# Second tile of x loaded between the halves of the first weight pair, its norm sums ahead of the first tile's second chunk

**Profile.** How to read it: one execution, slowest core, us unless ns; L and a number is a source line. 1 busy time by engine, 2 the same in 40 slices (tenths; PEclk the granted TensorE clock), 3 DMA queues, 4 the chain that set the end, 5 groups by cost and what they waited for, 6 DMA issues and landing times.

```text
span 2364.9 us, 33575 instructions; the slowest of 8 cores (2360.3 to 2364.9 us)
## 1 busy us (share of the span) xinstructions
PE 2332.5 (99%) x14179; PEld 1292.2 (55%) x14179; DVE 936.9 (40%) x1613; ACT 577.1 (24%) x1027; POOL 446.6 (19%) x448
## 2 busy tenths in 40 slices
PE   7999999999999999999999999999999999999997
PEld 3555555555445555555555555555555555555554
DVE  3342232473577242232452323225655634224226
ACT  4301101342476101101331010114322420110124
POOL 2200000340575000000330000004200610000015
PEclk9999999999999999999999999999999999999999
DMA  9243323347403242322242234221423144224214
GB/s 200 45 54 36 45 27 36 37 59 173 80 2 36 28 54 36 45 27 37 37 50 32 36 39 51 36 36 19 56 36 38 19 55 51 29 36 50 34 25 144
DMA packets 189238, 116.43 MB, mean 49 GB/s; under 512 B 12320, under 2 KB 186560, under 8 KB 189088
## 3 DMA queue, kind: packets, MB, share of 16 engines
q0 software_dynamic: 170048, 90.66, 30.1%
q1 hardware_dynamic: 18496, 22.78, 3.2%
q10 hardware_dynamic: 544, 0.85, 0.1%
HBM read 183.29 MB, written 14.88 MB: 84 GB/s over the span
## 4 chain that ended last, share of the span: by engine, by line
PE 94%; DVE 2%; DMA 2%; ACT 1%; POOL 0%; issue 0%; SPq 0%; DVEq 0%; POOLq 0%; ACTq 0%
PE ps L646 25%; PE ps L640 25%; PE ps L685 24%; PE ps L1173 7%; PE ps L1000 2%; PE ps L812 2%; PE ps L806 2%; PE ps L1303 2%; PE ps L1058 2%; DVE arena L510 2%; DMA arena<-xT 1%; DMA vb<-arena 0%; DVE arena L688 0%; PE ps L904 0%; DMA arena<-vb 0%
## 5 line engine op out<-in xcount | busy, mean ns | idle before, releaser
L640 PE MATMUL ps<-arena 128*128 128x412 bf16 (+1 forms) x3520 | 689.2, 338 | 4.2 <-DVE arena L510 4.0
L646 PE MATMUL ps<-arena 128*128 128x412 bf16 (+1 forms) x3520 | 686.1, 338 | 0.1
L657 DVE TENSOR_TENSOR arena<-arena,ps 128x412 bf16<-128x412 f32 (+1 forms) x440 | 256.5, 583 | 924.9 <-ACT arena L655 924.7
L685 PE MATMUL ps<-arena 128*128 128x412 bf16 (+1 forms) x3520 | 618.8, 338 | 0.0
L655 ACT ACTIVATE arena<-ps 128x412 f32<-128x412 f32 (+1 forms) x440 | 226.1, 514 | 1349.0 <-PE ps L646 1343.4
L640 PEld LDWEIGHTS ps<-arena 128*128 128x128 bf16 x3520 | 343.6, 98 | 278.7 <-DVE arena L510 9.5
L646 PEld LDWEIGHTS ps<-arena 128*128 128x128 bf16 x3520 | 344.2, 98 | 270.0 <-issue 0.4
L685 PEld LDWEIGHTS ps<-arena 128*128 128x128 bf16 x3520 | 343.6, 98 | 270.5
L688 DVE SCALAR_TENSOR_TENSOR arena<-ps,arena 128x412 f32<-128x412 f32 (+1 forms) x480 | 280.2, 585 | 242.8 <-PE ps L685 242.5
L441 POOL TENSOR_TENSOR arena<-arena 128x412 f32<-128x412 f32 (+3 forms) x222 | 236.3, 1065 | 187.2 <-ACT arena L429 168.9
L510 DVE SCALAR_TENSOR_TENSOR arena<-arena,ps 128x412 bf16<-128x412 f32 (+3 forms) x280 | 169.8, 635 | 86.9 <-ACT ps L503 86.9
(11 more groups left out here) (83 smaller groups left out, 798.3 us busy)
## 6 DMA issues: line engine op xcount, KB each, us to landing
arena<-ffn_w_gate POOLq DMA_DIRECT2D x43, 512.0 KB, 7.6
arena<-ffn_w_up POOLq DMA_DIRECT2D x43, 512.0 KB, 9.3
arena<-ffn_w_down POOLq DMA_DIRECT2D x32, 512.0 KB, 8.6
yT<-arena SPq DMA_DIRECT2D x16, 412.0 KB, 3.9
arena<-ffn_w_down POOLq DMA_DIRECT2D x16, 384.0 KB, 7.0
arena<-a_w_pw POOLq DMA_DIRECT2D x12, 512.0 KB, 12.6
arena<-b_w_in POOLq DMA_DIRECT2D x12, 512.0 KB, 8.6
vb<-arena SPq DMA_DIRECT2D x8, 512.0 KB, 5.2
```

The lines of the kernel that those rows point to most:

```text
L640: P.emit("pe", (lambda e, k=k, jj=jj, t0=t0, w=w, bg=bg, wgv=wgv: e.matmul(psum[:, bg, 0:w], wgv[:, k, jj * 128:(jj + 1) * 128], XN[:, k, ...
L646: pk = P.emit("pe", (lambda e, k=k, jj=jj, t0=t0, w=w, bu=bu, wuv=wuv: e.matmul(psum[:, bu, 0:w], wuv[:, k, jj * 128:(jj + 1) * 128], XN[: ...
L657: dd = P.emit("dve", (lambda e, s=s, w=w, bu=bu, hj=hj, t0=t0: e.tensor_tensor(out=HB[:, hj, t0:t0 + w], in0=ST[:, s, 0:w], in1=psum[:, bu ...
L685: pk = P.emit("pe", (lambda e, jj=jj, mm=mm, t0=t0, w=w, b=b, wdv=wdv, n=n: e.matmul(psum[:, b, 0:w], wdv[:, jj, mm * 128:(mm + 1) * 128], ...
```

**Old kernel.**

| what | value |
|---|---|
| median of 3 runs | 2365.48 us (2364.87 to 2365.59) |
| the profiled execution's own time | 2366.46 us |
| span of its slowest core | 2364.9 us (cores: 2360.3 to 2364.9) |
| TensorE matmul busy | 2332.5 us, 99% of the span |
| VectorE, ScalarE, GpSimd busy | 936.9, 577.1, 446.6 us |
| granted TensorE clock, 20 to 25, 25 to 30, 30 to 35, 35 to 40 us | 1.00, 0.69, 0.63, 1.00 of full |
| TensorE matmul busy in 0 to 100 us | 84.37 us |
| DMA busy share in the first 1/40 of the span | 0.9 or more |

**Reference program.**

```python
def rms_norm(x, g):
    y = x * lax.rsqrt(jnp.mean(x * x, axis=-1, keepdims=True) + RMS_EPS)
    return y * g

def swiglu(x, w_gate, w_up, w_down):
    return (jax.nn.silu(x @ w_gate) * (x @ w_up)) @ w_down

x = x + 0.5 * swiglu(rms_norm(x, ffn1_norm[i]), ffn1_w_gate[i], ffn1_w_up[i], ffn1_w_down[i])
x = x + Mixer(rms_norm(x, mix_norm[i]))
x = x + 0.5 * swiglu(rms_norm(x, ffn2_norm[i]), ffn2_w_gate[i], ffn2_w_up[i], ffn2_w_down[i])
```

**Patch.** The two loads of tile 1 of x are issued between the first and the second halves of the first two weight units; before, they were issued behind all four halves. In `start_group` the sums and the norm of tile 1 now stand between the first chunk's products and the second chunk's products of tile 0, with 8 warm-up products ahead of them and 6 behind them; before, both chunks' products came first, and 10 warm-up products stood behind the sums. At step 15 of the group 8 norm multiplies are emitted in place of 4.

```diff
         def first_pair(self, gate):
             for half in range(2):
+                if half:
+                    load_x(1, "pool")
                 for v in range(2):
...
             W.first_pair(ld_x[0, 0])
         elif ti < 4:
             W.topup(limit=2 * ti)
-        load_x(ti, "pool")
+        if ti > 1:
+            load_x(ti, "pool")
...
         norm_in(0, (5, 2, 2, 6))
         nrm.pieces_sq(1)
         acquire(0)
-        waiting = [products(hj, 0) for hj in (0, 1)]
-        norm_in(1, (0, 10))
+        waiting = [products(0, 0)]
+        warm_up(8)
+        norm_in(1, (0, 6))
+        waiting.append(products(1, 0))
         for it in waiting:
             gate(*it)
...
-            pump(4)
+            pump(8 if i == 15 else 4)
             if i in sums:
                 queue_norm(nrm, sums[i])
```

**Estimate beforehand.** The prediction took the start's chain through the second tile of x as the bound, TensorE being busy after about 100 us. Gains of 4.5 and 0.49 us, less about 1 for the clock, were put as 2365.5 - 4.3 = 2361.2 us, range 2358.6 to 2364.6.

**After the run.** The edit hardly moved the run time (-0.23%).

| | before | after |
|---|---|---|
| median of 16 runs, us | 2365.81 | 2360.15 |
| ratio after to before (95% interval) | | 0.9977 (0.9969 to 0.9986) |
| profiled execution: own time, span of the slowest core, us | 2366.46, 2364.9 | 2359.45, 2357.9 |
| spans of the eight cores, lowest and median, us | 2360.3, 2361.45 | 2355.5, 2356.4 |

The kernel became faster by 0.23%, some 5.4 us (3.3 to 7.3 by the interval). The ratio leaves out the runs in which a group of cores ran at a lower clock.

The account below looks back on a forecast made before the run.

Parts of the forecast that it names:

- the second halves held the queue for 4 to 5 us: Start, load queue: second weight halves delay the second tile by 4 to 5 us; moved, it lands near 23.5 us.
- the multiplies would start at 27.5 to 28 us: Start, second tile's norm: its multiplies begin near 27.5 to 28 us instead of 32.44.
- the second tile's product would come 4.5 us sooner: Start, TensorE: second tile's product 4.5 us sooner, the second chunk, 2.8 us, filling time spent on warm-up products.
- the third tile's landing would cap the gain: Start, third tile's load: keeps its queue place, lands near 38 to 41 us, capping the gain at about 4.5 us.
- the eight multiplies in one batch give 0.49 us: Fifth tile: one batch takes 0.49 us of a gate multiply out of the way, 5 us gain in all.
- a fallen clock in the gaps: Start, new gaps before the second chunk: a drop of the clock would take back about 1 us.
- the way to the other side: Start: second halves land after 32 us, second chunk waits at lowered clock; 2 us more, 2367.5 us; slower given 0.09.

**Why the prediction was right, and where its terms were off.**

The main cause of the 5.4 us: the second tile of x lands some 5 us sooner (its last square starts at 22.1 us in the median of the cores, 27.1 before), because it no longer queues behind two weight halves, and the sums stand ahead of the products that need those halves. The start of the tile's norm multiplies shows it: 30.91 us before and 26.05 us after in the median of the cores, 4.86 us sooner. Neither part does it alone. With the loads moved alone the ratio to the kernel before was 1.0003 (0.9993 to 1.0012): TensorE waited 4.86 us for the second gate half, and the sums stood behind it. With the order changed alone it was 1.0000 (0.9990 to 1.0011): that square started at 28.0 us in the median, no sooner than before.

Point by point:

- That the second halves held the queue for 4 to 5 us and the multiplies would start at 27.5 to 28 us: right in kind, a little too careful. They started at 26.81 us on the slowest core, 26.05 in the median. The second halves, forecast near 28 us, landed at 26.5 and 28.8.
- That the second tile's product would come 4.5 us sooner and the third tile's landing would cap the gain at about that: right in size, 4.55 us in the median when the third tile's multiplies start, but in part by luck, since most of what is missing from 4.86 has another reason. The landing costs 1.32 us on the slowest core, 0.55 and 0.13 on two others and nothing on the rest; with 1 MB less to load ahead of it, the stretch from the second tile's multiplies to the third's was 18.95 us on all eight cores. That stretch was 18.64 us before, so 0.31 us goes to a wait that was not foreseen. The second tile's up product waits for a bank that the first tile's gate multiply frees, behind the eight norm multiplies on VectorE. The order on VectorE is the old one; the product gets this bank because the change calls the warm-up twice where it was called once, and each call takes the next of six banks in turn. Without any warm-up products around the sums the product began 4.76 or 4.77 us after the first multiply on six cores, as before the change, and not 5.07. No run gives the bank back and leaves the warm-up products in.
- That the eight multiplies in one batch give 0.49 us: right. From the third tile's multiplies to the fifth tile's last gate product it is 39.8 us where four are emitted (before, and with either part alone) and 39.3 us where eight are, on each of the eight cores.
- That a fallen clock in the gaps would take back about 1 us: the mis-sized term. The clock did fall, on several cores already at the first chunk's up product (2.76 us for eight on the slowest core, against 1.56). On six cores that work ends before the tile's second piece is squared, so it costs nothing: the multiplies start 3.79 us after that square starts. On two cores, whose piece landed early, TensorE was late for the sums, and this stretch was 4.90 and 4.10 us, a loss of 1.1 and 0.3 us. Before the change the lower clock had a price of the same kind: on four cores the last sums ran at half speed in the gap, and the stretch was 4.47 us. So in the median nothing is taken back. Without any warm-up products around the sums the kernel took 2360.6 us in one run.
- That the second halves could land after 32 us, the way to the other side: on the slowest core they landed by 28.8 us, and the wait for them was 0.76 us, hidden under the multiplies, which last to 31.33 us. On one other core the wait was 1.51 us, and 0.38 us of it showed in the start of the third tile's multiplies.

The sum by the medians: -4.86, +0.31, about +0.1 for the third tile, -0.49: -4.9 us; the median span of the cores fell by 5.05 us. The forecast gain was 4.3 us, and what it lacked is about the clock's term. (Its own terms, 4.5 and 0.5 less about 1, add up to 4.0.) A gain of over 0.2% had been given a chance of 0.43, a change within 0.2% one of 0.48; the measured 0.23% is just over the line, and its interval, 0.14 to 0.31%, reaches to both sides of it.

**What to carry to other kernels.**

In the queue here each load landed only after all that was issued ahead of it, so put first what starts the longest chain (here a norm: square, sum, root, multiply) and last what is wanted at the end of it; then move the work that needs the late transfer behind that chain in the engine's order, or the early landing is worth nothing. Products that fill a wait pay only if that wait is not itself set by another engine or a load: here the new order without the early load gave a ratio of 1.0000. When one load is moved up, look at once at the next tile's landing, and when a call that takes a buffer in turn is added, at which buffer the next product gets and when that one comes free: here the first cost up to 1.32 us on a core and the second 0.31 us on seven cores of eight. Read all the cores, since the slowest one shows neither the typical wait nor every wait.

**What the runs showed of the hardware.**

The same program had its TensorE clock at different levels on different cores at the same time. From 20 to 25 us of the profiled execution after the change, by the windows of all cores (busy time, granted clock, DMA share, GB/s):

```profile
core 4: us, PE busy (x), PEclk, DMA share, GB/s
...
20.00:25.00 5.00, 3.63 (x20) 1.00 1.39 136
...
core 5: us, PE busy (x), PEclk, DMA share, GB/s
...
20.00:25.00 5.00, 4.76 (x20) 0.73 1.33 133
```

Core 4 had the full 2.4 GHz throughout, core 5 was at 1.2 GHz for part of the stretch, after both had done the same products at about 63% busy (0.35 us in every 0.55) while they followed VectorE's multiplies. Before the change the cores ranged from 0.62 to 1.00 in this stretch. The Trainium skill ("TensorE: Matmul & The Clock Gate", Part 1 on the clock gate) says that what watches the activity runs free of the kernel's start, so that the point of a change varies from run to run; the spread over the cores agrees with that, and no run here tests it further.

Landings followed the order of issue in GpSimd's queue throughout the start, before and after, on the slowest cores. The Trainium skill ("DMA: Bandwidth & Descriptors", Two DMAs through the same engine are not ordered) says that within one queue of one DMA engine descriptors start in order and are pipelined; the landings here (19.7, 22.3, 25.2, 28.0 us before; 19.7, 23.0, 26.5, 28.8 us after) came in the order of issue, which agrees with it; no row here shows the start of a single descriptor.
